# One expert-weight transfer in eight issued by ScalarE behind its Silu, and ScalarE's loop over pairs unrolled

**Profile.** How to read it: one execution, slowest core, us unless ns; L and a number is a source line. 1 busy time by engine, 2 the same in 40 slices (tenths; PEclk the granted TensorE clock), 3 DMA queues, 4 the chain that set the end, 5 groups by cost and what they waited for, 6 DMA issues and landing times.

```text
span 1823.9 us, 28517 instructions
## 1 busy us (share of the span) xinstructions
PE 1762.8 (97%) x11689; PEld 1397.5 (77%) x11689; DVE 982.4 (54%) x1401; ACT 709.6 (39%) x1086; POOL 21.4 (1%) x14
## 2 busy tenths in 40 slices
PE   7999999999999998899999999999999999999997
PEld 4999988999899996699997899988884454454443
DVE  2988759887784545764545886376671111111111
ACT  4444464444644444654445633456631111110110
POOL 0000000000000000000000111000000000000000
PEclk8999999999999999999999999999999999999999
DMA  9998728997495431355442322443389999999997
GB/s 397 404 374 335 292 99 307 361 343 302 164 357 192 187 127 70 111 205 199 178 179 97 139 104 105 158 169 125 133 329 373 424 426 426 425 426 425 425 425 291
DMA packets 45312, 483.77 MB, mean 265 GB/s; under 512 B 5024, under 2 KB 5152, under 8 KB 6048
## 3 DMA queue, kind: packets, MB, share of 16 engines
q1 hardware_dynamic: 44928, 480.81, 66.4%
q10 hardware_dynamic: 288, 1.57, 0.2%
HBM read 481.31 MB, written 1.05 MB: 264 GB/s over the span
## 4 chain that ended last, share of the span: by engine, by line
PE 81%; DMA 7%; DVE 7%; ACT 4%; issue 2%; DVEq 0%; SPq 0%; ACTq 0%
PE psG L473 46%; PE psA L473 20%; PE psS L473 13%; DMA mem<-stream 4%; DMA ring<-stream 3%; ACT H L1683 1%; DVE mem L2708 1%; PE psA L576 0%; DVE X L2378 0%; DVE parts L2317 0%; DVE mem L2363 0%; PE psS L1481 0%; DVE H L2459 0%; ACT nst L1684 0%; DVE mem L2957 0%
## 5 line engine op out<-in xcount | busy, mean ns | idle before, releaser
L473 PE MATMUL psG<-parts 128*128 128x256 f32 x6016 | 766.4, 286 | 14.0 <-DVE parts L2317 3.7
L473 PEld LDWEIGHTS psG<-parts 128*128 128x128 f32 x6016 | 743.7, 193 | 38.9 <-issue 18.5
L473 PE MATMUL psA<-parts 128*128 128x512 f32 x1376 | 336.3, 394 | 1.5 <-DVE parts L2648 1.0
L473 PEld LDWEIGHTS psA<-parts 128*128 128x128 f32 x1376 | 250.9, 188 | 68.3 <-issue 19.1
L2255 DVE TENSOR_TENSOR parts<-ring,parts 128x2048 fp32r<-128x2048 f32 x80 | 183.1, 2289 | 113.5 <-ACT parts L1648 111.8
L1648 ACT ACTIVATE parts<-ring 128x2048 fp32r<-128x2048 f32 x80 | 152.9, 1911 | 81.5 <-PE psA L473 81.4
L2246 DVE SCALAR_TENSOR_TENSOR mem<-ring,silc,mem 128x1536 f32<-128x1536 f32 (+1 forms) x98 | 138.8, 1417 | 2.5
L473 PE MATMUL psS<-ring,mem 128*64 128x512 f32 (+1 forms) x580 | 130.6, 593 | 4.5 <-DMA ring<-stream 3.6
L473 PE MATMUL psG<-mem 128*128 128x128 f32 (+4 forms) x848 | 129.0, 383 | 2.3 <-DVE hparts L2985 1.1
L2317 DVE TENSOR_TENSOR parts<-ring,parts 128x1024 fp32r<-128x1024 f32 x76 | 93.4, 1236 | 59.4 <-ACT parts L1669 58.0
L2549 DVE TENSOR_TENSOR mem<-mem,psS 128x512 f32<-128x512 f32 x16 | 11.0, 687 | 210.3 <-PE psS L473 210.3
(11 more groups left out here) (395 smaller groups left out, 1448.5 us busy)
## 6 DMA issues: line engine op xcount, KB each, us to landing
ring<-stream SPq DMA_DIRECT2D x244, 1536.0 KB, 8.6
mem<-stream SPq DMA_DIRECT2D x59, 1536.0 KB, 23.9
X<-x_in SPq DMA_DIRECT2D x1, 1024.0 KB, 17.8
ring<-stream SPq DMA_DIRECT2D x1, 1024.0 KB, 23.4
mem<-masks ACTq DMA_DIRECT2D x1, 1024.0 KB, 4.8
x_out<-X SPq DMA_DIRECT2D x4, 256.0 KB, 3.6
ring<-stream SPq DMA_DIRECT2D x1, 512.0 KB, 25.1
mem<-gain_in ACTq DMA_DIRECT2D x1, 512.0 KB, 5.2
```

The source lines that it names most:

```text
L473: return nc.tensor.matmul(out, lhsT, rhs, start=start, stop=stop, skip_group_check=True)
```

**Old kernel.**

- time, median of 3 runs: 1828.35 us (1823.99 to 1828.64)
- profiled execution, its own time: 1825.86 us
- span of the profiled execution: 1823.9 us
- TensorE matmul busy: 1762.8 us, 97%
- VectorE busy: 982.4 us, 54%
- ScalarE busy: 709.6 us, 39%
- GpSimd busy: 21.4 us, 1%
- moved by DMA: 483.77 MB, 265 GB/s over the span
- mean granted TensorE clock: 0.992 of full speed

**Reference program.**

```python
def hier_moe(h, w_rg, b_rg, w_re, b_re, w_eg, w_eu, w_ed):
    ...
    # each token picks 2 of 32 experts
    def expert_block(args):
        xb, e = args
        return (jax.nn.silu(xb @ w_eg[e]) * (xb @ w_eu[e])) @ w_ed[e]
    yb = lax.map(expert_block, (buf.reshape(total_blk, MOE_BLOCK, dm), blk_expert))
    y = yb.reshape(total_blk * MOE_BLOCK, dm)[dest] * gate_s[:, None].astype(h.dtype)
    return jax.ops.segment_sum(y, tok_s, num_segments=n_tok).reshape(b, s, dm)
```

**Modification.** Of the transfers of chunks 11 to 127, SyncE skips those with (m - 11) divisible by 8: 11, 19, ..., 123. ScalarE issues them on its own DMA queue: chunk 11 + 8p right behind the Silu of pair p. The destination, the source, the semaphore that TensorE waits for and the condition for the slot (chunk 8p used) are as they were. ScalarE's loop over the pairs, which had two pairs in its body, becomes sixteen pairs in a row. The `dense` branch, which does not run here, gets the same treatment.

```diff
--- before.py
+++ after.py
@@ -307,8 +307,9 @@
             sp.wait_ge(chunk_used, c)
             expert_chunk(5 + LATE)
             for m in range(STORE, 8 * NP):
-                sp.wait_ge(chunk_used, c + m - STORE + 1)
-                expert_chunk(m)
+                if (m - STORE) % 8:
+                    sp.wait_ge(chunk_used, c + m - STORE + 1)
+                    expert_chunk(m)
 
             for b in range(4):
                 h, t = divmod(b, 2)
@@ -2165,6 +2166,11 @@
                 def step(r, p):
                     ac.wait_ge(sem("sp_gate"), r * 2 + (p + 1))
                     A(HSIL, psS[:, 0, :], ACT.Silu).then_inc(sem("sp_si"), 1)
+                    m = STORE + 8 * p
+                    if m < 8 * NP:
+                        at, done, _ = slot_of(m)
+                        ac.wait_ge(chunk_used, BASE["moe"] + 8 * p + 1)
+                        nc.scalar.dma_start(at, source_of(m)).then_inc(done, 16)
                     ac.wait_ge(sem("sp_ht"), r * 2 + (p + 1))
                     A(HT.rearrange("p f s -> p (f s)"), psS[:, 0, :], ACT.Copy).then_inc(sem("sp_htout"), 1)
                     if not isinstance(r, int) or p < NP - 1:
@@ -2173,13 +2179,8 @@
                     outcome(r, p, 1)
 
                 selected(0, 0)
-                step(0, 0)
-                step(0, 1)
-                with ac.Fori(0, NP // 2 - 2) as r:
-                    for j in range(2):
-                        step(r, 2 + j)
-                step(0, NP - 2)
-                step(0, NP - 1)
+                for p in range(NP):
+                    step(0, p)
 
             def dense():
                 ac.wait_ge(sem("dn_ps"), 1)
@@ -2190,9 +2191,14 @@
                 for j in range(NP):
                     ac.wait_ge(sem("dn_ps"), 2 + j + 1)
                     A(GB[j // 8][:, j % 8 * 512:(j % 8 + 1) * 512], psG[:, j % 2, :], ACT.Copy).then_inc(sem("dn_bc"), 1)
-                with ac.Fori(0, E * FE, 2) as i:
-                    silu(i, 4 * NF)
-                    silu(i, 4 * NF + 1)
+                for p in range(NP):
+                    for j in range(8):
+                        silu(0, 4 * NF + 8 * p + j)
+                    m = STORE + 8 * p
+                    if m < 8 * NP:
+                        at, done, _ = slot_of(m)
+                        ac.wait_ge(chunk_used, BASE["moe"] + 8 * p + 1)
+                        nc.scalar.dma_start(at, source_of(m)).then_inc(done, 16)
 
             ac.wait_ge(sem("cols_in"), 16)
             A(silc[:, :], col("c", 0, 8), ACT.Silu).then_inc(sem("silc_ready"), 1)
```

**Outcome.** New time over old: 1.0032, so close to no change.

| | before | changed |
|---|---|---|
| median | 1827.34 us (8 runs, 1823.99 to 1828.69) | 1833.10 us (8 runs, 1830.42 to 1834.46) |
| span of the profiled execution | 1823.9 us | 1831.1 us |
| moved by DMA | 483.77 MB | 483.79 MB |

The ratio is 1.0032 (95% interval 1.0021 to 1.0043): slower by 0.3%, 5.8 us between the medians. Of the 7.2 us between the two spans 1.9 us arise ahead of the expert stage, whose first gate matmul starts at 1368.78 us before and at 1370.68 us after; that part of the kernel was not touched, and over the seven profiles of this case that matmul starts anywhere between 1368.59 and 1371.16 us. (The first down matmul of pair 15 starts 2.2 us behind that end in both kernels.)

The account below looks back on a forecast made before the run. The prediction took the expert stage to be bound by its transfers, with the DMA engines full. A 2.7 us late start plus 2.8 us for the pass made +5.5 us, or 0.3%: 1834 us, range 1829 to 1841.

Parts of the forecast that it names:

- late start: Start of the expert stage: with chunk 11 behind the Silu, chunk 12 starts the engines, so the full stretch ends 2.7 us later.
- What bounds the stage: Expert stage: bound by transfers, 16 DMA engines full (share 1.01), TensorE living off eleven chunks loaded ahead, a lead gone at the end.
- The pass: Pair 14: ScalarE's transfer lands ahead of waiting ones, making chunk 117 3.7 us late; less 0.9 us to spare, 2.8 us.
- 0.9 us of slack: Pair 15: the time TensorE had to spare before chunk 124, taken off the 3.7 us.
- in pair 15 nothing jumps: Pair 15: no transfer lands ahead of others there; TensorE only had about 0.9 us to spare before chunk 124.
- strongest way to a milder result: Expert stage: new queue gets a small share, or chunk 123 passes too late; only 2.7 us stay, 1831 us.
- A loss of rate from two queues taking turns: Expert stage's transfers: would cost more than forecast; 1% of 434 us is 4.3 us.
- The unrolled loop: ScalarE's loop over the pairs: ScalarE has long idle times, so its issue and the unrolled loop cost nothing there.

**Why the prediction was right, and the steps of it that missed.**

The prediction was 1834 us, 5.5 us of loss, from two terms: 2.7 us for a late start of the stream and 2.8 us for a transfer that passes others near the end. Measured were 1833.10 us, 5.8 us over the kernel before, and 5.3 us within the expert stage, from its first gate matmul to the end of its last up matmul. That the number came so close is partly luck: by themselves the two terms measured 2.0 and 2.5 us in the stage, and a third one that the forecast did not have, TensorE's slower clock behind a longer wait, seems to have added about 0.8 us.

**The cause.** Two of the fifteen moved transfers make the loss: chunk 11, the first after the stage's idle stretch, which starts the stream 2.6 us late, and chunk 123, which lands ahead of chunks that TensorE needs sooner. With those two given back to SyncE and the other thirteen left on ScalarE's queue, the kernel took 1826.73 us, a ratio of 1.0003 (0.9994 to 1.0012) to the kernel before, and the stage 435.8 us against 436.1 us.

**What bounds the stage: right.** The forecast said that the transfers fill the DMA engines and that the lead of eleven loaded chunks is gone at the end. From 1500 to 1800 us both kernels move 425 to 426 GB/s in each 100 us, and TensorE waits for chunks in the last pairs. A delay of the stream at its start therefore reaches the end, and a pass in the middle does no harm while TensorE has chunks in hand or can catch up later. With the first and the last of the moved transfers given back, chunk 109 was still read 1.8 us later than before, and nothing of that was left at the end of the stage.

**The late start, forecast 2.7 us: right in mechanism, a little too large.** Before the expert stage's first slot comes free the DMA engines stand idle. SyncE used to start them with chunk 11, 2.84 us after the first gate matmul. Now chunk 11 waits for the Silu and chunk 12, whose slot comes free one chunk later, starts them at 5.42 us: 2.6 us late. With only chunk 123 given back, the wait for chunk 123 ended at 429.38 us into the stage against 426.76 before, still 2.6 us late. The stage grew by 2.0 us (438.2 against 436.1), because before the change TensorE waited another 0.53 us behind chunk 123, for chunk 124, and now did not. That kernel took 1828.76 us, ratio 1.0018 (1.0009 to 1.0027). With only chunk 11 given back the ratio fell from 1.0032 to 1.0008 (0.9999 to 1.0017).

**The pass, forecast 2.8 us: right in size, wrong in its path.** The forecast let chunk 117 (in pair 14, the last pair but one) be a whole transfer (3.7 us) late, took off 0.9 us of slack (the difference that it writes down, 1799.99 - 1799.0, is 1.0), and said that in pair 15, the last, nothing jumps. Three things were otherwise:

- Chunk 117 was 2.7 us late, not 3.7, with only chunk 123 passing (406.6 against 403.9 us). ScalarE's transfer had not finished when chunk 117 landed: from issue to landing it took 12.6 us there, against about 35 us for its neighbours on the full queue, and by 1776.2 us, just before chunk 117 was read, 0.90 of its 1.57 MB had been moved. By the forecast's own reckoning chunk 117 would then have cost only 2.7 - 0.9 = 1.8 us.
- The rest came from chunk 122, in pair 15. With only chunk 123 passing, TensorE waited for it, and it landed where chunk 123 used to (427.25 against 426.76 us). Chunk 122 is read ahead of chunk 123, so it was late by about one transfer. TensorE needs 11.36 us from there to the end of the stage, so before the change chunk 122 could have come as late as 436.14 - 11.36 = 424.78 us without harm. 427.25 - 424.78 = 2.5 us is the cost of the pass, the same 2.5 us by which the stage grew (438.6 against 436.1). These 11.36 us come from that same profile, so this tells where the time was lost and is no second measurement. The timed runs gave 1.5 us, with an interval from nothing to 3.1 us. The step that failed is "in pair 15 nothing jumps": the transfer that jumped in pair 14 still held back the chunks of pair 15.
- With both delays together the wait for chunk 117 grew to 2.18 us, the granted clock fell to 0.62 and 0.53 in the next 4 us, and eight scatter matmuls took 3.69 in place of 2.12 us. The forecast had no such term. About half of it was hidden: with filler matmuls in that wait the scatter was back at 2.11 us, a new wait of 0.80 us for chunk 122 appeared, and 0.8 us were saved in a single profile.

The Trainium skill, "DMA: Bandwidth & Descriptors", section "Queues, rings and completion order", says that each DMA engine takes turns between the queues that have work, packet by packet. The trace agrees. While both queues had work in pair 14 of the changed kernel, from 1774.5 to 1781 us, ScalarE's queue moved 121 packets and SyncE's 118.

The Trainium skill, "DMA: Bandwidth & Descriptors", section "Issuing engines are not separate DMA queues", says that a second issuing engine saves only time on the sequencer, as all share the same 16 engines. The traces agree as to the rate: 425 GB/s with one queue and 425 to 426 with two. The order in which chunks land did change, and with it the time.

**The rivals.** The forecast's strongest way to a milder result, a small share for the new queue that leaves only the late start and 1831 us, did not come: the two terms were both there. A loss of rate from two queues taking turns is ruled out by the rate, 425 to 426 GB/s, and by the thirteen transfers that cost nothing in the end. The unrolled loop costs nothing either: with it alone the kernel took 1825.68 us, ratio 0.9998 (0.9989 to 1.0007).

**What stays open.** The two terms measured each by itself (2.5 and 2.0 us in the stage) sum to 4.5 us of the 5.3 us. With the filler matmuls, and so without the slow clock, the stage was just 4.5 us over the kernel before. That fits, but profiles of equal transfer order differ by 0.5 us, so the 0.8 us of the slow clock are not shown beyond doubt. The size of each term also hangs on what it is measured against. Set beside the kernel with both transfers given back (435.8 us) in place of the kernel before (436.1 us), the late start costs 2.4 us and the pass 2.8 us. The timed runs split the loss otherwise, 3.3 us for the late start and 1.5 us for the pass, each with an interval of 1.6 us to either side; they show that the two together make the loss, but not that it falls in halves.

**What to carry to other kernels.**

Where a stage's transfers fill the DMA engines, moving one to another queue changes only the order in which chunks land, so ask two questions: does it delay the first transfer after an idle stretch, and which chunks does the last jump hold back while the consumer has no lead left? To price a jump, take every chunk up to the one that jumped, not just the next wait, and compare the new landing time with the latest one that does no harm, counted backwards from the end. Transfers moved in between, while there is a lead or time to catch up, cost nothing and gained nothing here.

**What was not expected of the hardware.**

- A wait of 2.18 us between matmuls, in a stage with small waits before it, was enough for the granted clock to fall (0.62 and 0.53 in the two windows from 1780 to 1784 us); with a wait of 1.29 us at the same place, when chunk 11 was given back, the scatter behind it kept its 2.13 us. With filler matmuls in the longer wait, so that TensorE stood idle for only 0.30 us ahead of chunk 117, the granted clock stayed at 1.00 in the same two windows.
- A transfer on the empty queue landed in 12.7 us, beside a full one whose transfers took about 35 us. While both had work the two queues shared the engines about evenly. From 1774.5 to 1781 us of the changed kernel (queue, kind: packets, MB, share of the engines' time; `q10` is ScalarE's, `q1` SyncE's):

```profile
q10 hardware_dynamic: 121, 1.49, 54.5%
q1 hardware_dynamic: 118, 1.25, 45.6%
```

ScalarE issued that transfer at 1771.26 us, and its first packet came at about 1774.7 us, 3.4 us later. Its bytes were nearly through at 1781.5 us, and a few last packets of 0.02 MB in all followed until it landed at 1784.0 us. So the 12.7 us are 3.4 us ahead of the first packet, 6.8 us for 1.57 MB at somewhat over half of the rate, and 2.5 us for the last packets. On idle engines, before the change, the first transfer of the stage landed in 6.3 us, and its first packet came within 0.8 us of the issue.
